# Reordering the vector and scalar queues in a chunkwise recurrence: when the diagonal blocks are awaited, and where a chunk's first exponentials and key pair are made

**Trace summary.** The page is one execution under the profiler, slowest core; times in us unless marked ns, Lnnn a source line. Parts: engine busy times, 40 slices in busy tenths (PEclk is TensorE's granted clock), DMA queues, the critical chain, the costliest instruction groups (busy, mean ns, idle before and its releaser), DMA issues. The chain is left out here.

```text
span 2792.7 us, 39243 instructions
## 1 busy us (share of the span) xinstructions
PE 2707.8 (97%) x14071; PEld 2263.1 (81%) x14071; DVE 1839.4 (66%) x2869; ACT 1241.5 (44%) x2153; POOL 1462.6 (52%) x1127
## 2 busy tenths in 40 slices
PE   7999999999997999999999979999999998999999
PEld 5788888888886888888887868888888877888887
DVE  7777777772338778777833368878888864445353
ACT  7444444444444444343445446655556543222221
POOL 0555555555445455555555466667777545353541
PEclk9999999999999999999999989999999999999999
DMA  6333333333453433332343356655566566555562
GB/s 191 98 114 88 109 109 93 108 106 95 117 155 117 125 101 100 98 113 84 113 131 96 106 147 157 156 130 137 129 155 157 138 202 220 165 182 173 174 179 73
DMA packets 537000, 366.03 MB, mean 131 GB/s; under 512 B 65526, under 2 KB 469096, under 8 KB 536808
## 3 DMA queue, kind: packets, MB, share of 16 engines
q1 hardware_dynamic: 536808, 363.52, 45.8%
HBM read 251.27 MB, written 112.20 MB: 130 GB/s over the span
## 5 line engine op out<-in xcount | busy, mean ns | idle before, releaser
L849 POOL TENSOR_TENSOR w_low<-w_raw,w_high 128x512 fp32r<-128x512 f32 x479 | 687.0, 1440 | 635.1 <-ACT w_high L957 635.1
L887 PE MATMUL p_x<-h_high,w_high 128*128 128x512 f32 x1280 | 501.4, 392 | 14.3 <-ACT u L1139 9.9
L887 PE MATMUL p_x<-h_low,w_high 128*128 128x512 f32 x1280 | 499.5, 390 | 0.0
L887 PE MATMUL p_x<-h_high,w_low 128*128 128x512 f32 x1280 | 499.3, 390 | 0.0
L957 ACT ACTIVATE w_high<-w_raw 128x512 fp32r<-128x512 f32 x479 | 296.4, 626 | 250.5 <-PE p_z L887 141.3
L887 PEld LDWEIGHTS p_x<-h_high,w_high 128*128 128x128 f32 x1280 | 241.1, 188 | 68.3 <-ACT u L1139 12.0
L887 PEld LDWEIGHTS p_x<-h_high,w_low 128*128 128x128 f32 x1280 | 241.0, 188 | 50.3 <-issue 0.5
L887 PEld LDWEIGHTS p_x<-h_low,w_high 128*128 128x128 f32 x1280 | 241.0, 188 | 50.4
L887 PE MATMUL p_z<-h_high,w_high 128*128 128x512 f32 x640 | 249.1, 389 | 0.0
L887 PE MATMUL p_z<-h_high,w_low 128*128 128x512 f32 x640 | 249.0, 389 | 0.0
L887 PE MATMUL p_z<-h_low,w_high 128*128 128x512 f32 x640 | 249.0, 389 | 0.0
(11 more groups left out here) (340 smaller groups left out, 5954.4 us busy)
## 6 DMA issues: line engine op xcount, KB each, us to landing
w_raw<-in_w_in_dram SPq DMA_DIRECT2D x160, 512.0 KB, 5.2
branch_scratch<-ring SPq DMA_DIRECT2D x176, 256.0 KB, 5.2
gate_scratch<-ring SPq DMA_DIRECT2D x96, 256.0 KB, 6.0
ring<-gate_scratch SPq DMA_DIRECT2D x96, 256.0 KB, 3.9
hin<-branch_scratch SPq DMA_DIRECT2D x16, 1280.0 KB, 11.7
zin<-branch_scratch SPq DMA_DIRECT2D x16, 1024.0 KB, 7.4
m_wo_raw_lead<-in_w_out_c_dram SPq DMA_DIRECT2D x43, 256.0 KB, 3.0
xin<-in_x_dram SPq DMA_DIRECT2D x16, 512.0 KB, 4.0
```

The costliest lines, as they stand in the source:

```text
L849: nc.gpsimd.tensor_tensor(wl(j), place(p, j), wh(j).bitcast(F32), ALU.subtract).then_inc(low, 1)
L887: x = nc.tensor.matmul(to[:], w(j)[:, k, :], h[:, j, k, :], start=(opens and k == 0 and a == 0), stop=(k == HK - 1 and a == 2), skip_group ...
```

**Timings so far.**

| what | value |
|---|---|
| median of 3 runs | 2792.38 us |
| span of the profiled execution (first to last instruction) | 2792.7 us |
| granted TensorE clock, mean of the span | 0.988 |
| PE busy | 2707.8 us (97%) |
| DVE busy | 1839.4 us (66%) |
| POOL busy | 1462.6 us (52%) |
| ACT busy | 1241.5 us (44%) |
| recurrence, 1633 to 2246 us of the span | PE busy 589.8 of 613.0 us, DVE 501.9, POOL 410.3, ACT 356.0 |

**Reference program.**

```python
# B, per chunk: scores with a decay for each key channel, and a state
scores = einsum('bhtk,bhtsk,bhsk->bhts', q, exp(g_t - g_s), k)
o      = scores @ v + (q * exp(g)) @ state
state  = exp(g_last) * state + (k * exp(g_last - g)).T @ v
# C, per chunk: a unit lower triangular system, then a state
m      = (k @ kb.T) * decay_strict
u, w   = triangular_solve(eye + m, [v, k * exp(g)])
e      = u - w @ state
o      = (q * exp(g)) @ state + a_qk @ e
state  = exp(g_last) * state + k_state.T @ e
```

**Change tried.** Three groups of calls are moved; no instruction is added, removed or altered, and the orders of PE, POOL and SP stay as they are.

1. DVE: `unit_diagonal(v)` moves from behind `level_pred(w, 2)` to behind `level_128(w)` and `level_kq(w, 5)`. The first two calls of `substitute(v, ...)` move back with it, behind `level_pred(w, 4)` and `level_kq(w, 6)`.
2. ACT: `blocks_in(v)` moves behind `level_exp(w, 5)` and `level_exp(w, 6)`; it waits for `unit_diagonal(v)`.
3. `level_exp(v, 0)` on ACT moves from the end of a chunk to the place behind `copy_hk(w)`, and `pair_kq(v)` on DVE from the beginning of chunk v to the place behind `state_c(w)`.

```diff
@@ scalar (ACT)
                     level_exp(w, 4)
                     copy_w(w, 6)
+                    level_exp(w, 5)
+                    level_exp(w, 6)
                     if v < win:
                         blocks_in(v)
-                    level_exp(w, 5)
-                    level_exp(w, 6)
                     if v < win:
                         level_exp(w, 7)
...
                     if v < win:
                         copy_hk(w)
+                        level_exp(v, 0)
                     rstd_c(w, 0)
                     square_h(w)
                     rstd_c(w, 1)
                     if v + 1 < win:
                         key_norms(v + 1)
-                    if v < win:
-                        level_exp(v, 0)
@@ vector (DVE)
                     if w > 0:
-                        pair_kq(w)
                         residual(w)
...
                     level_kq(w, 3)
                     level_pred(w, 2)
-                    if more:
-                        unit_diagonal(v)
                     level_kq(w, 4)
-                    if more:
-                        substitute(v, (14, 13, 12))
                     level_pred(w, 3)
                     level_128(w)
                     level_kq(w, 5)
+                    if more:
+                        unit_diagonal(v)
                     level_pred(w, 4)
                     if more:
+                        substitute(v, (14, 13, 12))
+                    level_kq(w, 6)
+                    if more:
                         substitute(v, (11, 10, 9))
-                    level_kq(w, 6)
                     level_pred(w, 5)
...
                     if more:
                         state_c(w)
+                        pair_kq(v)
                     weigh_h(w)
                     result_c(w, 0)
```

**Outcome.** The edit hardly moved the run time (+0.16%).

The changed kernel took a median of 2795.36 us in 20 runs (2793.12 to 2798.92), the kernel before beside it 2791.49 us in 20 runs (2787.25 to 2795.38). The ratio is 1.0016, with a 95% interval of 1.0009 to 1.0022: 3.9 us more, within the 0.2% that the prediction called no change. The forecast was 2793.8 us and + 1.4 us.

A forecast was written before the change was run, and what follows sets the result against it. PE, busy 97% of the span, was taken to bound the kernel. From 2792.7 us: -12.1 (X, clock), +8.4 (XT), +4.1 (SH), +1.0 (chunk w = 0), together +1.4, so 2794.1; median forecast 2793.8 us, range 2787 to 2802.

The forecast's parts named there:

- The freed head: Chunk's head on DVE: moving `pair_kq` away gives a lead that is lost again at POOL's product; costed at nothing.
- The waits for X and the dips: In 14 chunks, DVE's waits for the blocks X and drops of the clock go away: -12.1 us.
- XT 0.60 us a chunk: Second `products_ds` on PE waits for XT because the substitution ends 0.82 us later: 14 x 0.60 = 8.4 us.
- SH 0.29 us a chunk: `norm_h` on PE waits for the state SH, delayed by the pair ahead of it: 14 x 0.29 = 4.1 us.
- The two prices: PE's waits for XT (0.60 us) and SH (0.29 us), added to 36.90 for a new chunk of 37.8 us.
- Chunk w = 0, + 1.0 us: In chunk w = 0 the pair stands before an idle of only 0.59 us, so SH and PE are 1.0 us later.
- The base: Starting figure of the sum: the profiled span of 2792.7 us, taken as 0.3 us above the median.
- Rival A: Substitution not late, XT and SH in time, only the 12.1 us go: 2780.3 us; chance 0.14.
- Rival B: TensorE's clock falls in more chunks because of the new waits: 2807.8 us if in half of 14; chance 0.12.
- Rival C: Pair takes 2.06 us, SH wait 0.70, XT wait 0.9: chunks of 38.5 us, 2803.6 us; chance 0.12.
- second reckoning by that rule: Pair beside GpSimd under the exclusive rule: first half waits some 0.5 us, second short, 1.75 us; sum 1.7 us higher.

The follow-up runs named there:

- e3: The changed kernel with `pair_kq(v)` moved behind `state_h(w)`, exponentials still early; 2792.46 us, ratio 0.9998 to the kernel before.
- e5: The changed kernel with one wait added on POOL, holding a chunk's third differences until both pair products are made; 2791.44 us, ratio 1.0009 to the kernel before.
- e2: The kernel before with only the pair and its exponentials moved as in the change, substitution left in place; 2794.45 us, ratio 1.0006.
- e4: The changed kernel with selections 5 and 6 moved behind the whole substitution; 2794.12 us, ratio 1.0011 to the kernel before.
- e8: The kernel before with memset behind the third selection, selections 5 and 6 behind the substitution, `level_exp(w, 5)` ahead of `blocks_in`; 2780.72 us, ratio 0.9969.
- e7: The kernel before with only `level_exp(v, 0)` made early on ACT, pair left at the chunk's head; 2787.51 us, ratio 0.9996.
- e10: The kernel before, unchanged, in its third profile; 2786.47 us in one execution.

**Why the prediction was right, and where it wasn't.**

- **The freed head is worth nothing.** Right: `an_keys` stands at 8.72 us after the chunk's start, before at 8.74. Much of the lead is lost even earlier: DVE waits for `products_ks`, 31.6 us in 13 waits, about what it waited for hx_inv before (2.24 us a chunk), and starts `residual` 1.14 us after the chunk's start instead of 2.54.
- **The waits for X and the dips, - 12.1 us.** The sign was right, the size wrong, and this is the largest miss: the step took one execution's loss for the kernel's. Above 14 chunks of 36.88, 516.3 us, the three profiles of before lie at 12.4, 4.6 and 6.6 us, 7.9 on average. With 7.9 in place of 12.1 the sum is + 5.6 us; 2.5 to 6.1 us was measured (1.0009 to 1.0022 of 2791). Three executions are few: 7.9 is itself a rough figure.
- **XT 0.60 us a chunk.** Apart from one wait of 1.2 us, which before had as well, PE's matmuls wait (7.7 - 1.2) / 14 = 0.46 us and the weight load in front of them (11.3 - 1.4) / 14 = 0.71, and chunks in which XT alone is late are 37.55 (e3, e5): 0.67 more than 36.88. The substitution came 27.90 - 27.15 = 0.75 us later, where 0.82 was planned. The later stores and reloads of the inverse, costed at nothing, show in no wait of PE or DVE.
- **SH 0.29 us a chunk.** 37.85 - 37.55 = 0.30, so the size was right. The reason given was right in part: the pair took 1.08 + 0.61 = 1.69 from start to start where the forecast put 1.63. But that length is not the pair's own. The forecast had the places right, the end of POOL's differences at 32.5 us and the pair's start at 1757.1 - 1725.10 = 32.0 (measured 32.52 and 31.91). From this it concluded that "GpSimd is nearly done" and took the pair at the fixed length of the earlier trace rows; in the change and its variants the first product is held until POOL's run is over, so the pair's end follows from POOL's end, however early the pair starts. The e2 run shows where the forecast's arithmetic fails: with the substitution in its old place it gives a state 0.20 us later than before and no wait (1760.09 - 1.43 + 1.63 = 1760.29 against 1760.88); measured was a wait of 0.70. That POOL's end lay so near the pair's planned start made the fixed length come out about right here.
- **The two prices were added.** That gave 37.8 where 37.85 was measured, but they are two paths into the same chunk, of which the longer counts: XT alone makes 37.55, the pair alone 37.83, both 37.85. It is luck that 0.60 + 0.29 = 0.89 lies near the longer one, 0.95. Had one tried to win by repairing XT alone, the sum would have promised 0.6 us a chunk; e4 gave 0.02.
- **Chunk w = 0, + 1.0 us.** The stretch from PE's first matmul of the recurrence to the second chunk's start took 53.4 us after, and 53.1, 52.9 and 53.2 in the three profiles of before: about 0.4, a miss of 0.6. With the pair in the same place it took 53.7 in e2 and 52.7 in e4, so even the 0.4 is not shown to be the pair's.
- **The base.** The forecast took the span for the time. Each run's time is about 1.7 us above the span of the same execution (after: 2797.89 against 2796.2), so the profiled execution of before, by an estimate from this, stood some 2 us above its median (2792.7 + 1.7 against 2792.38), not 0.3.
- **Rival A** (the gain comes through) fell for the reason given: XT had too little to spare. Its chunks of 36.9 are real, though, and e8 has them. **Rival B** (the clock) fell: no chunk after has a dip, with a wait of over 0.4 us for XT in every one and a granted clock of 1.00 in all 14. In before, e7 and e10 the chunks with a dip were those above 39 us. **Rival C** (a dearer seam) had the right mechanism and too high a price: GpSimd beside the pair does lengthen it, to 1.93 us for one product in e2, yet what the pair then ends by is POOL's run, which follows the chunk's own start, and no chunk with the early pair passed 37.88.

**What to carry to other kernels.**

When a step is moved early, follow everything that it releases on other engines: here two exponentials let GpSimd run on, without a gap, into the place to which the vector products had been moved. Two late paths into one cycle are not summed: undo each alone, since the shorter hides behind the longer and its repair brings nothing until the other is repaired as well. And where the waits to be removed are irregular, one profile is no base; three profiles of the same kernel gave 4.6 to 12.4 us for what the change removes.

**What was not expected of the hardware.**

In these runs a VectorE product of two SBUF operands could be held by GpSimd for longer than one operation. In e2 it began at 1757.02, during the decayed queries, and two more GpSimd operations went ahead of it, until 1758.40; 0.55 us later it was done. Its length was 0.68 to 0.69 beside an idle GpSimd (e3, e5), 1.16 in the change, 1.93 in e2, and each time the end lay 0.55 us behind GpSimd's. The Trainium skill (SBUF — State Buffer, "Who interferes with whom") calls the port that the two engines share an exclusive lock. The trace agrees that they exclude each other, and the forecast's second reckoning by that rule (first product held, second short, 1.75 us in all) has the form of what the change shows (1.08 + 0.61 = 1.69). That the later one goes as soon as the earlier ends, as the forecast read it, e2 does not bear out. In the earlier trace rows the engines took turns (1.10 for the product, 1.17 for the difference beside it), in e2 they didn't; what decides that was not tried. VectorE's updates of the state S stand beside the same GpSimd operations, with one large operand in SBUF and one in PSUM: 342 ns each on average in the change, where the updates of SH, of the same shape and with GpSimd idle, took 334 there and 343 in the kernel before. No lengthening by GpSimd is to be seen in them.
